# The last contraction tile of the down projections on 64 rows instead of 128

**Trace summary.** How to read it: one execution, slowest core, us unless ns; L and a number is a source line. 1 busy time by engine, 2 the same in 40 slices (tenths; PEclk the granted TensorE clock), 3 DMA queues, 4 the chain that set the end, 5 groups by cost and what they waited for, 6 DMA issues and landing times.

```text
span 1576.2 us, 31014 instructions
## 1 busy us (share of the span) xinstructions
PE 1514.1 (96%) x11566; PEld 1435.7 (91%) x11566; DVE 1050.6 (67%) x1672; ACT 862.2 (55%) x1347; POOL 317.6 (20%) x474
## 2 busy tenths in 40 slices
PE   6999999999999999988999999999999897899998
PEld 5989999899999998878999899899998787899997
DVE  5667877563378775667877576688776665766545
ACT  4766555465565554555656356665554555544533
POOL 2102222211222222212222220032210461221101
PEclk9999999999999999999999999999999999899999
DMA  7543656453336564442656454435564353455550
GB/s 260 164 167 110 211 186 234 141 185 120 120 110 211 186 236 141 157 162 81 214 186 212 169 198 155 147 129 201 180 244 153 120 175 107 141 183 193 194 204 27
DMA packets 36666, 264.65 MB, mean 168 GB/s; under 512 B 4767, under 2 KB 4826, under 8 KB 7792
## 3 DMA queue, kind: packets, MB, share of 16 engines
q1 hardware_dynamic: 33552, 255.59, 46.6%
q0 software_dynamic: 3040, 8.05, 1.9%
HBM read 262.50 MB, written 1.12 MB: 167 GB/s over the span
## 4 chain that ended last, share of the span: by engine, by line
PE 81%; DVE 11%; ACT 5%; issue 2%; DMA 1%; POOL 0%; SPq 0%; ACTq 0%; DVEq 0%
PE bank L1487 20%; PE bank L1488 19%; PE bank L1489 19%; PE bank L1498 10%; PE bank L1497 5%; DVE w_lo L807 3%; DVE tmp L856 2%; PE bank L1532 1%; ACT tmp L398 1%; PE bank L1640 1%; ACT w_hi L324 1%; DVE acc L844 1%; DVE tmp L888 1%; PE bank L1541 1%; DVE h_lo L852 1%
## 5 line engine op out<-in xcount | busy, mean ns | idle before, releaser
L807 DVE TENSOR_TENSOR w_lo<-w_raw,w_hi 128x2048 fp32r<-128x2048 f32 (+2 forms) x220 | 543.3, 2473 | 219.6 <-ACT w_hi L324 219.5
L1487 PE MATMUL bank<-h_hi,w_hi 128*128 128x256 f32 x2032 | 579.3, 285 | 2.6 <-DVE w_lo L807 2.6
L1488 PE MATMUL bank<-h_lo,w_hi 128*128 128x256 f32 x2032 | 575.0, 283 | 0.0
L1489 PE MATMUL bank<-h_hi,w_lo 128*128 128x256 f32 x2032 | 574.9, 283 | 0.0
L324 ACT CAST w_hi<-w_raw 128x2048 fp32r<-128x2048 f32 (+2 forms) x220 | 445.4, 2025 | 5.4 <-DVE proj L872 2.8
L1487 PEld LDWEIGHTS bank<-h_hi,w_hi 128*128 128x128 f32 x2032 | 388.5, 191 | 8.7 <-issue 4.1
L1488 PEld LDWEIGHTS bank<-h_lo,w_hi 128*128 128x128 f32 x2032 | 388.6, 191 | 0.1
L1489 PEld LDWEIGHTS bank<-h_hi,w_lo 128*128 128x128 f32 x2032 | 388.6, 191 | 0.0
L1498 PE MATMUL bank<-act_both,w_hi 128*128 128x512 f32 x704 | 248.9, 399 | 0.0
L736 ACT ACTIVATE tmp<-bank,par 128x256 f32<-128x256 f32 x181 | 93.4, 561 | 227.9 <-PE bank L1489 227.4
L1246 DVE SCALAR_TENSOR_TENSOR tmp<-bank,par,tmp 128x255 f32<-128x255 f32 (+1 forms) x362 | 155.4, 477 | 85.0 <-ACT tmp L736 82.3
(11 more groups left out here) (166 smaller groups left out, 2124.8 us busy)
## 6 DMA issues: line engine op xcount, KB each, us to landing
w_raw<-w_std SPq DMA_DIRECT2D x181, 1024.0 KB, 4.9
w_raw<-w_down SPq DMA_DIRECT2D x40, 1408.0 KB, 6.1
act_both<-vec_dram POOLq DMA_DIRECT2D x56, 128.0 KB, 3.6
w_raw<-w_gate SPq DMA_DIRECT2D x4, 1280.0 KB, 5.5
x<-xT SPq DMA_DIRECT2D x2, 512.0 KB, 4.8
out<-x SPq DMA_DIRECT2D x4, 256.0 KB, 2.3
par<-params SPq DMA_DIRECT2D x1, 499.0 KB, 9.2
cst<-consts SPq DMA_DIRECT2D x1, 256.0 KB, 5.8
```

Source lines behind the costliest of these rows:

```text
L807: dve.tensor_tensor(w_lo[:, slot, 0:width], w_raw[:, slot, 0:width], w_hi[:, slot, 0:width].bitcast(F32), ALU.subtract).then_inc(lo_ready, 1)
L1487: pe.matmul(dst, wh, xh, start=first, stop=False, skip_group_check=shared)
L1488: pe.matmul(dst, wh, xl, start=False, stop=False, skip_group_check=shared)
L1489: done = pe.matmul(dst, wl, xh, start=False, stop=last, skip_group_check=shared)
```

**Starting point.**

| what | value |
|---|---|
| time, median of 3 runs | 1577.53 us (1576.76 to 1577.86) |
| the profiled execution: its time, its span | 1577.86 us, 1576.2 us |
| TensorE matmul busy (PE) | 1514.1 us, 96% of the span |
| TensorE weight load busy (PEld) | 1435.7 us, 91% |
| VectorE busy (DVE) | 1050.6 us, 67% |
| ScalarE busy (ACT) | 862.2 us, 55% |
| chain that ended last: PE, DVE, ACT | 81%, 11%, 5% |
| L1498 PE, 128x512, 704 matmuls | mean 399 ns each |
| L1497 PE, 128x256, 704 matmuls | mean 281 ns each |
| one stretch of a down projection, 264 to 304 us | PE busy 40.00 of 40.00 us, granted clock 1.00 |
| L978 DVE, the zeroing of `act_pad` | once, 485 ns, at 1.4 us |

**Computes.**

```python
D_MODEL = 1024
SEQ = 256
DEPTH = 4
D_FF = 2752      # first four layers
D_FF_2 = 2816    # fifth block

def conv_gated_ffn(h, w_up, conv_w, conv_b, w_down):
    u = h @ w_up
    C = u.shape[-1]
    u = lax.conv_general_dilated(u, conv_w[:, None, :].astype(u.dtype), window_strides=(1,),
                                 padding=[(CONV_W - 1, 0)], dimension_numbers=('NWC', 'WIO', 'NWC'),
                                 feature_group_count=C) + conv_b
    gate, val = jnp.split(u, 2, axis=-1)
    return (jax.nn.silu(gate) * val) @ w_down

for layer in range(DEPTH):
    ...
    h = rmsnorm(x, ffn_norm[layer])
    x = x + conv_gated_ffn(h, ffn_w_up[layer], ffn_conv_w[layer], ffn_conv_b[layer], ffn_w_down[layer])
```

**Change tried.** In layers 0 to 3 the weights and activations of tile 21 are cut to their lower 64 rows, so that its two matmuls contract over 64 rows instead of 128. The other 21 tiles, the order of the matmuls and the number of them stay as they were. The zeroing of the activation's upper rows, its semaphore and the wait for it are removed.

```diff
-        act_pad = act_both[HALF:P, FT - 1, :, :].rearrange("p a b -> p (a b)")
...
-        pad_zero = sem("pad_zero")
...
-            dve.memset(act_pad.bitcast(F32), 0.0).then_inc(pad_zero, 1)
...
                         weights = [w_tile(slot, k, P, 0) for k in range(a, b)]
+                        rows = [slice(0, HALF if layer < 4 and k == FT - 1 else P) for k in range(a, b)]
+                        weights = [tuple(w[r, :] for w in pair) for r, pair in zip(rows, weights)]
                         if layer < 4:
-                            hidden = [(act_hi[:, k, :], act_both[:, k, :, :].rearrange("p a b -> p (a b)"))
-                                      for k in range(a, b)]
+                            hidden = [(act_hi[r, k, :], act_both[r, k, :, :].rearrange("p a b -> p (a b)"))
+                                      for r, k in zip(rows, range(a, b))]
                             done = wide_product(pj[slot], weights, hidden, a == 0, b == FT)
                         else:
-                            hidden = [(act_hi[:, k, :], act_lo[:, k, :]) for k in range(a, b)]
+                            hidden = [(act_hi[r, k, :], act_lo[r, k, :]) for r, k in zip(rows, range(a, b))]
                             done = product(pj[slot][:, 0:S], weights, hidden, start=a == 0, stop=b == FT)
...
                     early = FT - 3
-                    if layer == 0:
-                        pe.wait_ge(pad_zero, 1)
```

**After the run.** The kernel now needs 0.66% more time.

The kernel with the change took 1588.2 us (1586.63 to 1589.1, 4 runs) against 1577.69 us before (1576.76 to 1578.68, 4 runs): a ratio of 1.0066, 95% interval 1.0053 to 1.0079. It became 10.5 us slower. The profiled execution has a span of 1587.3 us, 11.1 more than before.

What follows compares the result with a forecast made beforehand. TensorE, never idle in the down projections of layers 0 to 3, was taken as the bound. No saving, plus 32 shape changes at 0.19 us (6.1) or likely 0.33 (10.6), led to 1587.5 us, range 1580 to 1593.

Steps and rivals of the forecast that it cites:

- halving the rows gives nothing back: Down projections, layers 0 to 3: time goes by columns, 0.12 us for 256 and 0.23 for 512, so fewer rows save nothing.
- the loss would pass to the end: Down projections, layers 0 to 3: TensorE is never idle at full clock, so each matmul's start-to-start time passes to the end.
- the scores' 64-row matmuls price the change: The scores' switches between 128 and 64 rows price 32 chunks' changes: 0.19 us each at least, 0.33 likely.
- The price from the edges: Scores' delayed starts at entry and return, 0.09 + 0.10 = 0.19 us; times 32, 6.1 us, the lower price.
- The reasons it gave for a price below 0.33 us: Part of the scores' loss may lie between their own row halves; part of the drain may be hidden there.
- The 0.33 us: Loss in the scores' whole 1.29 us stretch, from 656.29 to 657.58; times 32, 10.6 us, the likely price.
- The rival of the prediction: A 64-row tile on the lower rows alone switches without loss; time stays at 1577.5 us; chance of same 0.11.
- The zeroing on VectorE: Removed zeroing, once, 485 ns at 1.4 us while first data were on their way; counted as nothing.

**Why the prediction was right in direction and size, and where its steps missed.**

The main cause: in 32 places TensorE goes from weights of 128 rows to weights of 64 and back, in a stream in which TensorE waits for nothing else. Each time the new weights aren't loaded behind the running matmul: the first load of the new shape began within 0.01 us of its matmul's start, where loads of the dense stream begin 0.11 to 0.24 us ahead. What holds that load back, the trace doesn't show. The changes made each of the four down projections 2.35 us longer (64.54 instead of 62.19 us), 9.4 of the 11.1 us by which the profiled spans differ. With twice the 64-row matmuls side by side, and as many changes of shape, the kernel took 1589.05 us, like the 1588.2 of the change; with the same matmuls placed apart, and twice the changes, it took 1603.31. So the time goes by changes, not by 64-row matmuls.

**That halving the rows gives nothing back: right.** The prediction said that matmul time goes by columns. Between 64-row matmuls side by side the steps are 0.12 us for 256 columns and 0.23 for 512, as with 128 rows. A load of 64 rows by 128 columns has 0.18 us in the trace and one of 128 rows by 128 columns 0.19. The Trainium skill, "TensorE: Matmul & The Clock Gate", section "LDWEIGHTS (loading the stationary operand)", says that a weight load's time goes by its columns and not by its rows; these two durations agree.

**That the loss would pass to the end: right.** TensorE was busy in the whole of a down projection before (62.19 of 62.19 us) and after (64.54 of 64.54), at a granted clock of 1.00, and the four stages' 9.4 us are in the end time: behind the fourth the kernel was 10.5 us later than before (1239.73 against 1229.22), at the end 11.1.

**That the scores' 64-row matmuls price the change: right in kind, mis-sized.** The prediction priced a change to 64 rows and back (a pair) by the scores, whose 64-row matmuls stood between 128-row ones in the kernel before: 0.19 us from the steps at the edges alone and 0.33 us from a whole stretch, 10.6 us in all. Gross, a pair costs 0.38 us: in the trace after, three tiles around one take 1.44 us instead of 1.06, and with two pairs in each chunk a down projection grew by 5.96 us, 0.37 for each of 16. By 32 pairs that is 12 us. The price from the edges missed half of it: it counted one long step at the entry and one at the return, and here there are two at each, the wait of the first matmul of the new shape and that of the one behind it. The reasons it gave for a price below 0.33 us weren't borne out. Its forecast of 1587.5 us, 10.0 above before, was set between the two prices and is not the sum of either.

**What was not foreseen: the ordinary tiles became faster.** The mean step of a tile away from the changes (its two matmuls, from start to start) fell from 0.353 to 0.347 us in five of eight chunks, about 0.6 us in each down projection and 2.4 us in four. The 0.33 us came near the net 0.29 a chunk (2.35 us by 8 chunks) because this gift was left out as well: the total of 1587.5 us was met with two terms off in opposite directions, which is luck. Where two 64-row tiles stood apart in each chunk, the step stayed at 0.353 in all but a part of one chunk, and the loss was more than doubled. What sets the step to one value or the other is open. In these down projections it changed only behind a tile with fewer rows, and not behind each; with tile 21 on 96 rows it alternated between 0.347 and 0.354 in the last six chunks, with no late load anywhere.

**The rival of the prediction, that a tile on the lower rows alone switches without loss: fell.** Tile 21 uses the lower 64 rows only, and each edge cost about 0.2 us.

**The zeroing on VectorE: nothing, by the trace.** It had stood in idle time; the first work of VectorE that waits for ScalarE's squares began at 6.01 us with it and 6.11 without. In the kernel with the change and another order of the tiles, which lacks the zeroing too, the first down projection began at 263.23 us, and in the kernel before at 263.17. No run took it out alone.

Of the 11.1 us between the profiled executions, 1.7 lie outside the down projections. 1.06 us of them lie before the first one, where the granted clock was 0.95 in the first 66 us of that execution instead of 1.00. With the other order of the tiles, whose code is the same up to there, that clock was 1.00 and the 1.06 us were gone, so they belong to the execution and not to the change. The 0.6 us behind the last one are open. The kernel before itself ranged from 1576.1 to 1579.77 us.

**What to carry to other kernels.**

A half-empty contraction tile isn't worth cutting to 64 rows in a dense stream of 128-row matmuls: it saves no time and paid 0.38 us for each return trip here, so padding with zeros is the cheaper form. Where 64-row matmuls can't be avoided, put them side by side: for two tiles the trip was paid once, and the second was free. Starting three chunks of eight with their 64-row tile, right behind that of the chunk before, took 0.81 us off each down projection. To find such a loss in a trace, look for weight loads that start together with their matmul after idle time that nothing in the profile ended, and price them by the length of the whole stage, not by the idle time.

**What the runs showed of the hardware beyond that.**

Weights of 96 rows load and run among those of 128 without any loss (61.79 us for a down projection, against 62.19 with 128 rows throughout). And a stream of identical matmuls at a granted clock of 1.00 had two steady steps, 0.347 and 0.353 us a tile, 1.8% apart. Which chunks had which differed between kernels that differ only in a few cut tiles. Over a chunk this makes 0.12 us (8.03 against 8.15), so three chunks weigh as much as one change to 64 rows and back.
